# Five priority streams, waits by chunk, kept rope tables and weights cast ahead in a two-layer recurrent decoder

**Profile.** The page is one execution under the profiler, slowest core; times in us unless marked ns, Lnnn a source line. Parts: engine busy times, 40 slices in busy tenths (PEclk is TensorE's granted clock), DMA queues, the critical chain, the costliest instruction groups (busy, mean ns, idle before and its releaser), DMA issues.

```text
span 3001.9 us, 46288 instructions; the slowest of 8 cores (2987.8 to 3001.9 us)
## 1 busy us (share of the span) xinstructions
PE 2159.7 (72%) x13392; PEld 1285.4 (43%) x13392; DVE 1639.3 (55%) x4497; ACT 1236.1 (41%) x3063; POOL 203.1 (7%) x381
## 2 busy tenths in 40 slices
PE   2435864687776789699779769699687567667767
PEld 1223442354443345355445345355454236434446
DVE  5567534566555455555456457555465446654543
ACT  3344332444433334434544454334433444432432
POOL 0000000000000000000000000000000000000000
PEclk9667987798888899899889889899799678778978
DMA  6654996654889845444335335445356445455445
GB/s 130 143 113 136 217 211 151 179 169 141 192 170 216 217 160 176 143 164 176 115 99 180 125 106 183 150 157 176 119 182 230 146 140 169 133 165 182 129 150 192
DMA packets 106613, 482.86 MB, mean 161 GB/s; under 512 B 11768, under 2 KB 45184, under 8 KB 58880
## 3 DMA queue, kind: packets, MB, share of 16 engines
q0 software_dynamic: 55824, 357.87, 42.8%
q1 hardware_dynamic: 50544, 122.04, 12.0%
HBM read 469.92 MB, written 82.05 MB: 184 GB/s over the span
## 4 chain that ended last, share of the span: by engine, by line
PE 53%; DVE 20%; ACT 10%; DMA 9%; issue 7%; DVEq 1%; SPq 0%; ACTq 0%; POOLq 0%
PE pd L570 34%; PE pb L570 11%; DMA wd<-wD 5%; DVE hn L1504 3%; DMA keepD<-wd 2%; PE pd L581 2%; DVE Usf L1348 1%; DVE ft L1614 1%; ACT junk L1197 1%; DVE h L1504 1%; PE pb L766 1%; PE po L778 1%; DVE ft L1726 1%; DVE h L1842 1%; ACT gB L1264 1%
## 5 line engine op out<-in xcount | busy, mean ns | idle before, releaser
L570 PE MATMUL pd<-hn,wd 128*128 128x384 bf16 (+1 forms) x3840 | 694.2, 338 | 144.9 <-DVE hn L1504 100.9
L570 PE MATMUL pd<-hid,wd 128*128 128x384 bf16 (+1 forms) x3072 | 530.9, 332 | 107.0 <-DVE hid L1865 52.1
L570 PEld LDWEIGHTS pd<-hn,wd 128*128 128x128 bf16 x3840 | 390.3, 103 | 404.8 <-issue 218.7
L570 PEld LDWEIGHTS pd<-hid,wd 128*128 128x128 bf16 x3072 | 307.9, 102 | 304.3 <-issue 152.2
L1307 ACT ACTIVATE rl<-pd 128x384 bf16<-128x384 f32 (+1 forms) x384 | 176.7, 482 | 343.4 <-PE pd L570 256.1
L570 PE MATMUL pb<-hn,wm 128*128 128x384 bf16 (+1 forms) x1344 | 251.3, 338 | 91.2 <-DVE hn L1504 54.6
L1842 DVE TENSOR_TENSOR h<-h,pd 128x384 f32<-128x384 f32 (+1 forms) x288 | 148.5, 528 | 230.9 <-PE pd L570 191.1
L1865 DVE TENSOR_TENSOR hid<-rl 128x384 bf16<-128x384 bf16 (+1 forms) x384 | 126.4, 344 | 260.9 <-ACT rl L1307 226.7
L2312 POOL DMA_DIRECT2D wd<-keepD x210 | 111.1, 529 | 1560.7 <-PE pd L570 1009.4
L570 PE MATMUL pb<-wm,hn 128*128 128x512 bf16 x816 | 191.8, 387 | 34.0 <-ACT gA L1064 20.6
L570 PEld LDWEIGHTS pb<-hn,wm 128*128 128x128 bf16 x1344 | 134.5, 103 | 186.6 <-issue 123.4
(11 more groups left out here) (345 smaller groups left out, 2950.5 us busy)
## 6 DMA issues: line engine op xcount, KB each, us to landing
wd<-keepD POOLq DMA_DIRECT2D x200, 1024.0 KB, 5.9
wm<-keepM POOLq DMA_DIRECT2D x65, 1024.0 KB, 6.0
wd<-wD POOLq DMA_DIRECT2D x40, 1024.0 KB, 17.6
keepD<-wd SPq DMA_DIRECT2D x40, 1024.0 KB, 14.9
wm<-wM POOLq DMA_DIRECT2D x13, 1024.0 KB, 15.5
keepM<-wm SPq DMA_DIRECT2D x13, 1024.0 KB, 11.0
h<-xT SPq DMA_DIRECT2D x40, 192.0 KB, 6.3
yT<-h SPq DMA_DIRECT2D x40, 192.0 KB, 3.0
```

The costliest lines, as they stand in the source:

```text
L570: pe.matmul(ps[0:m], wt[k], src[k], start=(k == 0), stop=(k == nk - 1)).then_inc(*P.up())
```

**Starting point.**

| | before |
|---|---|
| time, median of 3 (us) | 3004.34 (3004.18 to 3012.05) |
| profiled execution (us) | 3003.46 |
| its span, slowest core, 7 (us) | 3001.9 (cores 2987.8 to 3001.9) |
| mean granted TensorE clock, core 7 | 0.862 |
| PE busy | 2159.7 us, 72% |
| DVE busy | 1639.3 us, 55% |
| ACT busy | 1236.1 us, 41% |
| HBM read, written | 469.92 MB, 82.05 MB |

**Computes.**

```python
for i in range(DEPTH):                      # 2
    hn = rmsnorm(h, norm_mix[i])
    out = ab_mixer(hn, pos, ...) if i % 2 == 0 else cd_mixer(hn, ...)
    h = h + out
    hn = rmsnorm(h, norm_ff[i])
    h = h + matmul(square(relu(matmul(hn, w_ff1[i]))), w_ff2[i])
    gate = sigmoid(matmul(rmsnorm(h, norm_ple[i]), w_ple_gate[i]))
    h = h + gate * matmul(p[i], w_ple_proj[i])
y = rmsnorm(h, norm_final)

def rope(x, pos):
    half = x.shape[-1] // 2
    inv = ROPE_BASE ** (-arange(half) / half)
    ang = pos[:, None] * inv[None, :]
    cos, sin = jnp.cos(ang), jnp.sin(ang)
    x1, x2 = x[..., :half], x[..., half:]
    return concatenate([x1 * cos - x2 * sin, x1 * sin + x2 * cos], -1)
```

**Patch.**

- `schedule` makes five streams (fronts, dense, backs, chains, tables), and `weave` takes, among the units that could start within 0.05 us of the first, the one with the longest chain of work behind it; the dense stream's chain counts 90 us less. `follows` has further dependences for the buffers that the streams share.
- The first projection after a norm, and the first of `ff2`, wait for each 128-row chunk of their input just before the matmul that reads it; before, they waited for the last one.
- The rope tables are computed for block 0 alone and kept in DRAM (`ropeT`); later blocks load them and turn them by the block's angle, with four DVE operations (eight in the block with sample tokens).
- Of the dense weights, 13 of layer 0's 21 tiles and 12 of layer 1's are cast from DRAM to DRAM, issued by GpSimd during `back` of block 0; every load of those tiles reads the bf16 copy, and their stores fall away.

```diff
...
     if kind == "rope":
-        return 0, 1.5, 6.0
+        return (0, 1.5, 6.0) if b == 0 else (0, 0, 1.2)
...
-    if kind == "gates":
-        return [(step, u - 1)] if u else [(("norm", b, "nmix0"), 12)]
+    if kind in ("gates", "qk_m", "front_h") and u == 0:
+        out = [(("norm", b, "nmix1" if kind == "front_h" else "nmix0"), 12)]
+        p = ORDER.index((b, int(kind == "front_h")))
+        if p:
+            pb, player = ORDER[p - 1]
+            out += [end("back", pb, "h"), end("glu", pb)] if player else [end("back", pb, "m"), end("front_r", pb)]
+        return out
...
         if what in "bs":
+            out.append(end({"m": "vg_m", "r": "front_r", "h": "front_h"}[step[2]], b))
...
+def lag(step, u, need):
+    if step[0] == "load":
+        return 12.0
+    if need[0][0] == "norm" and need[1] == 12:
+        return -3.2 * ntiles(step[1]) / 3
+    return -1.5 if step[0] == "ff2" else 0.3
...
-    while len(out) < sum(len(s) for s in streams):
-        best = None
...
+    chain, after = {}, [0.0] * len(streams)
+    for i, unit in reversed(sorted_):
+        cost = work(*unit)
+        chain[unit] = max(after[i] + max(cost[0], 0.3), chain.get(unit, 0.0) + sum(cost) + 0.4)
+        after[i] = chain[unit]
+        for n in follows(*unit):
+            chain[n] = max(chain.get(n, 0.0), chain[unit])
...
-            at_ = max([0.0] + [ready[n] + (12.0 if step[0] == "load" else 0.3) for n in need])
...
-            if best is None or begin < best[0] - 0.05:
-                best = begin, i, step, u, dense, at_
-        _, i, step, u, dense, t = best
+                t = max(t, banks[dense][0])
+            could.append((max(t, free[0]), chain[step, u] - (90.0 if i == 1 else 0.0), t, i, step, u, dense))
+        first = min(c[0] for c in could)
+        _, _, t, i, step, u, dense = max((c for c in could if c[0] <= first + 0.05), key=lambda c: c[1])
...
-    mixers, dense = [], []
+    fronts, dense, backs, chains = [], [], [], []
...
         if layer == 0:
-            mixers += all_of("load", b) + all_of("norm", b, "nmix0")
-            mixers += spread(all_of("gates", b), all_of("qk_m", b), 0.0, 0.7) + all_of("rope", b) + all_of("vg_m", b)
-            mixers += spread(all_of("front_r", b), all_of("back", b, "m"), 0.0, 0.9) + all_of("back", b, "r")
+            fronts += all_of("load", b) + all_of("norm", b, "nmix0") + all_of("qk_m", b) + all_of("vg_m", b) + all_of("front_r", b)
+            chains += all_of("gates", b) + all_of("rope", b)
+            backs += all_of("back", b, "m") + all_of("back", b, "r")
         else:
-            mixers += all_of("front_h", b) + all_of("back", b, "h") + all_of("s5in", b) + all_of("s5", b) + all_of("glu", b)
+            fronts += all_of("front_h", b)
+            chains += all_of("s5in", b) + all_of("s5", b) + all_of("glu", b)
+            backs += all_of("back", b, "h")
...
-    return weave([mixers, dense, tables])
+    return weave([fronts, dense, backs, chains, tables])
...
+        AHEAD = [(0, n) for n in WD[8:]] + [(1, n) for n in WD[9:]]
...
-            def proj(ps, key, wt, src, m=128):
+            def proj(ps, key, wt, src, m=128, wait=()):
                 nk = len(wt)
                 for k in range(nk):
+                    if wait:
+                        pe.wait_ge(*at(*wait[k]))
                     pe.matmul(ps[0:m], wt[k], src[k], start=(k == 0), stop=(k == nk - 1)).then_inc(*P.up())
...
-                    if c == 0:
-                        pe.wait_ge(*at("hid", b, layer, g, 15))
-                    proj(ps[:, 0:NT], ("f2", b, layer, g, c), [w[:, k, (c % 2) * 128:(c % 2 + 1) * 128] for k in range(16)], [hid[:, k, 0:NT] for k in range(16)])
+                    proj(ps[:, 0:NT], ("f2", b, layer, g, c), [w[:, k, (c % 2) * 128:(c % 2 + 1) * 128] for k in range(16)], [hid[:, k, 0:NT] for k in range(16)],
+                         wait=[("hid", b, layer, g, k) for k in range(16)] if c == 0 else ())
                     if c % 2 == 1:
...
+                            mark(V, "y", b, c) if tag == "nfin" else mark(V, "hn", b, tag, c)
-                    act.wait_ge(*at("rope_" + "cs"[u], b))
-                    act.activation((C0, S0)[u][:, 0:NT], FT[7][:, 0:NT], AF.Sin, bias=(CHPI, CZERO)[u]).then_inc(*A.up())
-                    mark(A, "rope_" + ("cos", "sin")[u], b)
+                    if b == 0:
+                        act.wait_ge(*at("rope_" + "cs"[u]))
+                        act.activation((C0, S0)[u][:, 0:NT], FT[7][:, 0:NT], AF.Sin, bias=(CHPI, CZERO)[u]).then_inc(*A.up())
+                        act.activation(turn[:, 2 + u, :], turn[:, 1, :], AF.Sin, bias=(CHPI, CZERO)[u]).then_inc(*A.up())
+                        mark(A, "rope_" + ("cos", "sin")[u])
...
+                        if u == 0:
+                            dve.wait_ge(*at("rope_in", b))
...
+                        for _, i, base, view in parts:
+                            c, s = turn[:, 2, i:i + 1], turn[:, 3, i:i + 1]
+                            one, other = (arg, pos) if u == 0 else (pos, arg)
+                            dve.wait_ge(*V.own())
+                            dve.tensor_scalar(view(out), base(other), s, None, ALU.mult).then_inc(*V.up())
+                            dve.wait_ge(*V.own())
+                            dve.scalar_tensor_tensor(view(out), base(one), c, view(out), ALU.mult, ALU.subtract if u == 0 else ALU.add).then_inc(*V.up())
...
+                if b > 0 or (ring == "D" and (layer, name) in AHEAD):
                     return
...
+                            mark(pos_in, "pos")
+                        else:
+                            if b == 1:
+                                sp.wait_ge(*at("rope_kept"))
+                            for i in range(2):
+                                sp.dma_start(out=FT[7 + i][:, 0:TW], in_=ropeT[i]).then_inc(*pos_in.up())
+                            mark(pos_in, "rope_in", b)
...
+                        sp.wait_ge(*at("rope_base"))
+                        for i in range(2):
+                            sp.dma_start(out=ropeT[i], in_=FT[5 + i][:, 0:TW]).then_inc(*rope_out.up())
+                        mark(rope_out, "rope_kept")
...
-                    if gone[1] == 0:
+                    if gone[1] == 0 and (gone[0] == "M" or gone[2:] not in AHEAD):
...
+                if ring == "D" and (layer, name) in AHEAD:
+                    src = keepD[layer, j]
+                    pool.wait_ge(*at("ahead", layer))
+                elif b == 0:
...
+            def cast_ahead(layer):
+                name = next(ahead[layer], None)
+                if name is None:
+                    return
+                n, j = 2048 if name == "pp" else 4096, WD.index(name)
+                pool.dma_start(out=keepD[layer, j][:, 0:n], in_=D["wD"][layer, j][:, 0:n]).then_inc(*cast_in[layer].up())
+                mark(cast_in[layer], "ahead", layer) if name == WD[-1] else None
+            def back(b, kind):
+                for n, unit in enumerate(back_units(b)):
+                    if b == 0 and kind in "mh":
+                        cast_ahead(int(kind == "h"))
+                    yield
...
```

More of the change, by code:

```diff
@@ L118, in units @@
             "s5": len(s5_units(b)), "glu": 5, "oproj": 8, "ff1": 16, "ff2": 8, "ple": 8}[kind]
[L121 to L129, removed]
 def behind(first, second, lag):
@@ L197, in follows @@
         return [(("norm", b - 2, "nfin"), 12)] if b >= 2 else []
-    if kind == "gates":
-        return [(step, u - 1)] if u else [(("norm", b, "nmix0"), 12)]
+    if kind in ("gates", "qk_m", "front_h") and u == 0:
[5 more added lines that the diff above has]
+        return out
+    if kind in ("gates", "rope"):
+        return [(step, u - 1)] if u else [end("gates", b)]
     if kind == "qk_m":
-        return [(("norm", b, "nmix0"), 12)] + ([(step, u - 2)] if u >= 2 else [])
-    if kind == "rope":
-        return [(step, 0)] if u else [end("gates", b)]
+        return [(step, u - 2)] if u >= 2 else []
     if kind == "vg_m":
-        return [(step, u - 2)] if u >= 2 else [end("qk_m", b)]
+        return [end("qk_m", b), end("gates", b)] + ([(step, u - 2)] if u >= 2 else [])
     if kind == "front_r":
+        p = ORDER.index((b, 0))
+        out = [(step, u - 2)] if u >= 2 else [end("glu", ORDER[p - 1][0]) if ORDER[p - 1][1] else end("back", ORDER[p - 1][0], "r")] if p else []
+        return out + ([end("rope", b)] if u >= 2 * ntiles(b) else [])
+    if kind == "front_h":
         return [(step, u - 2)] if u >= 2 else []
-    if kind == "front_h":
-        return [(step, u - 2)] if u >= 2 else [(("norm", b, "nmix1"), 12)]
     if kind == "back":
@@ L231, in follows @@
         if what == "u":
-            return [] if oc else [end("back", b, "h"), end("tables", 0, 3)]
+            p = ORDER.index((b, 1))
+            before = [] if ORDER[p - 1][1] else [end("back", ORDER[p - 1][0], "r")]
+            return [] if oc else [end("back", b, "h"), end("tables", 0, 3)] + before
         if what == "A":
```

(132 more changed lines are left out.)

9 lines of the change are left out of this document (2 added, 7 removed).

**Outcome.** The kernel now needs 2.2% more time.

The changed kernel takes 3071.8 us (median, 3068.54 to 3075.63) against 3005.7 for the kernel before in the same comparison: a ratio of 1.0216, with a 95% interval of 1.0196 to 1.0236. The forecast was 2890 us. The profiled execution took 3070.44 us; its slowest core is core 0, with a span of 3068.9 us, a mean granted clock of 0.847 and PE busy for 2160.2 us, as much as before.

What follows compares the result with a forecast made beforehand. TensorE was taken to set the pace but starve in three places; casts 35, streams 30 and chunk waits 50 us, with rope counting nothing, sum to 115 us: 3004 - 115 = 2889, predicted as 2890 us, range 2790 to 2985 us.

Steps and rivals of the forecast that it cites:

- the casts are moved at no price into a stretch in which the DMA engines had a share of 0.62, and win 35 us: Block 0's first dense weight reads, 337 to 462 and 835 to 975 us: 46 us can be won, 35 us counted.
- Five streams fill a fifth of the holes of the first 337 us, worth 30 us: First 337 us, TensorE 47% busy: at 84% they would take 188 us; a fifth of 149 us counted, 30 us.
- Waits by chunk win a third of PE's 153 us of waits: Waits for `hn` and `hid`, 100.9 and 52.1 us: chunk waits and units drawn forward win a third, 50 us.
- The strongest way to a slower kernel: GpSimd queue: casts take 440 us, a quarter (110 us) delays needed loads, order wins 50: 3064 us; slower had chance 0.14.

**Why the prediction was wrong.**

**Main cause.** The casts from DRAM to DRAM make the kernel slower, and by more than everything else wins. Without them the changed kernel takes 2956 us instead of 3072, 116 us less; added alone to the kernel before, they cost about 100. Waits by chunk and the turned rope tables, without casts and with the old scheduler, bring 3005 to 2926 us, 79 less. The new order, added to that, brings 2926 to 2956, 30 more. In sum: 3005 - 79 + 30 + 116 = 3072; it closes because each step starts where the one before it ends.

**The step that failed: the casts are moved at no price into a stretch in which the DMA engines had a share of 0.62, and win 35 us.** The saving was there, but the sum had nothing for what the casts do to other transfers and to the engines' time.

- A mean share is not room for a burst. Nothing holds the casts, so GpSimd issued ten of them between 160 and 187 us and eleven within 5.4 us at 652 us. For 108 us and for 88 us the DMA engines were then full and PE, the matrix engine, did nothing. PE's waits in these two holes are 114.9 and 89.4 us.
- What waited was not what the sum looked at. It asked whether dense weights would come sooner; in the first hole the transfers that stopped PE were three loads of S5 table rows, 256 KB each, in SyncE's queue, that landed in 105.6 us instead of 6.7. They stopped ACT, then DVE, then PE, because each engine walks its part of the program in order. Only the second hole was a dense weight, queued behind the casts. With each cast cut into two of half the columns, packets of 4,096 instead of 32,768 bytes, the first wait was 49.5 us instead of 114.9; so the long packets were a part of it.
- The casts do add bytes. Each tile that is cast ahead still has to be loaded in block 0: HBM reads are 496.13 MB with the casts and 470.97 without them. In the packets of the trace a cast from DRAM to DRAM takes 9.2 us of all 16 engines for a tile; in the kernel before, at 337 to 462 us, a cast on the load's way into the weight slot took 6.6 us of them (128 packets of 0.83 us over 16 engines) and its store 2.6, together the same, so the later load comes on top. The profile has the two main DMA queues at 42.8 + 12.0% of 3001.9 us in the kernel before and at 45.3 + 9.4% of 3100.9 us with the casts added alone: 1645 and 1696 us, 51 more. In the changed kernel it is 1655 us without casts and 1706 with them, again 51 more.

The 35 us themselves were there, in the waits: outside the holes PE's waits on dense weights are 18.0 us in the changed kernel and 62.7 without its casts, and in the kernel before they fall from 61.0 to 4.3 us with the casts added. But the holes cost 204 us. Cast one by one behind other loads, layer 1's tiles opened no hole, and the kernel was still 26 us slower than without casts; the waits on weights hardly differ there (87.9 against 81.1 us), so where these 26 us go stays open.

**Five streams fill a fifth of the holes of the first 337 us, worth 30 us: wrong in sign.** The new order (five streams, longest chain first, further dependences) cost 30 us. Without casts, PE did 141.1 us of work in the first 337 us with the old scheduler and 127.1 with the new order. PE's waits for the norms' sums of squares grew with it from 59.7 to 96.5 us, while those for `hn` and `hid` fell from 80.6 to 37.7; the part of the order that costs the 30 us was not isolated.

**Waits by chunk win a third of PE's 153 us of waits for the normalised input `hn` and the hidden layer `hid`, 50 us: right in kind, too small.** With the old scheduler and without casts the same two waits fell by 72 us, nearly half, and the time by 79. The share of rope in the 79 us was not measured apart (DVE's busy time fell by 11 us), nor that of the units that the old scheduler moved because of rope's lower estimate.

**The strongest way to a slower kernel, the casts in front of other loads for 110 us while the rest wins only 50, giving 3064 us: near in number, and in good part by luck.** It had 116 and 79 - 30 = 49 us. Its mechanism, loads behind the casts in GpSimd's queue, is the second hole; the first was in another queue. Its 110 us were a quarter of 25 landings of 17.6 us, and no row gave the quarter or that landing time for a cast from DRAM to DRAM (65.0 us here); the measured 116 us are what is left of two holes of 204 us after what the casts saved elsewhere. The chance of 0.14 for a slower kernel was too low. The rows had what would have weighed it: 25 casts against 337 us in which other loads were already to come, and a diff in which no wait stands between one cast and the next.

**What to carry to other kernels.**

Before work is moved into an idle DMA stretch, look at how it will be issued: transfers that wait for nothing are issued together (here eleven within 5.4 us), and what they delay may be a small load in another queue on which an in-order engine stands. Price a transfer that is split into a copy ahead and a load later by the DMA engines' time of both; here the copy alone took longer, 9.2 us of all engines, than the load with a cast that it replaced, 6.6. And test the parts of a mixed change alone: here waits by chunk with the rope tables won 79 us, and the casts and the new order lost 146.

**What the hardware showed that was not expected.**

- A contiguous cast from DRAM to DRAM ran as packets of 32,768 bytes, 4.6 us each, and at 135 GB/s with the DMA engines full; casts into SBUF, with the stores beside them, ran at 209 GB/s at the same share.
- A queue of long packets slows the other queue too: the 256 KB load took 105.6 us beside packets of 32,768 bytes, 35.3 us beside packets of 4,096 bytes with the same bytes behind them, and 6.7 us before the change. What of the 35.3 us comes from the packets and what from the full engines was not separated. The Trainium skill's rule ("DMA: Bandwidth & Descriptors", section "Queues, rings and completion order") that the engines switch between queues at packet boundaries agrees with the direction of these three numbers; a turn of exactly one packet each was not shown.
- PE's granted clock was 0.50 and 0.51 in the two holes, in which PE did nothing: the lower of its two levels (1.2 GHz). On average it was 0.75 from 150 to 184 us, before the first hole, with PE busy for 20.1 us, and 0.91 in 975 to 1400 us, with PE busy for 346.9.
